# Small work of a hybrid block kernel moved by a few places against the weight stream

### What is the reference?

```python
def token_mixer(xn, w_in, ...):          # DEPTH 1, SEQ 256, D_MODEL 2048, head dim 128
    proj = jnp.einsum('btd,dc->btc', xn, w_in)     # 7168 columns + 16
    sb_q, sb_k, sb_v, dn_qkv, dn_z, dn_b, dn_a = jnp.split(proj, offs, axis=-1)
    o_sb = stick_breaking_attention(...)           # 8 heads
    ...
    dn_qkv = jax.nn.silu(causal_dwconv(dn_qkv, dn_conv_w))
    dq, dk, dv = jnp.split(dn_qkv, 3, axis=-1)
    q = l2norm(_heads(dq, DN_HEADS))
    k = l2norm(_heads(dk, DN_HEADS))
    ...
    o_dn = gated_delta_rule(q, k, v, g, beta)      # 8 heads
    o_dn = rmsnorm(o_dn, dn_out_gain) * jax.nn.silu(dn_z)
    return jnp.einsum('btc,cd->btd', concatenate([o_sb, o_dn]), w_out)

def stick_breaking_attention(q, k, v):
    ...
        z = einsum(q, k) * scale
        log_beta = jax.nn.log_sigmoid(z)
        log_1m = jnp.where(valid, jax.nn.log_sigmoid(-z), 0.0)
        later = lax.cumsum(log_1m, axis=3, reverse=True) - log_1m
        att = jnp.where(valid, jnp.exp(log_beta + later), 0.0)
        outs.append(einsum(att, v))

def gated_delta_rule(q, k, v, g, beta):
    ...
    L = jnp.where(strict, einsum(k_beta, k) * decay, 0.0)
    T_mat = triangular_solve(eye + L, eye)
    u, w = T_mat @ v_beta, T_mat @ (k_beta * exp(g))
    # then a scan over the chunks with the state S

def reference(x, ...):
    m = token_mixer(rmsnorm(h, ln_mix_pre), ...)
    h = h + rmsnorm(m, ln_mix_post)
    f = conv_ffn(rmsnorm(h, ln_ffn_pre), ...)      # D_FF 5632, causal conv of width 3, GELU gate
    h = h + rmsnorm(f, ln_ffn_post)
```

### What was edited?

Seven places or orders are changed, and no arithmetic. The last of the six convolved groups does its four convolution tiles at places 1, 4, 7, 10 of the group in place of 1, 3, 5, 8, and its Silu at 12 in place of 11 (place 108, was 107). The square root of the key norms goes from the batch's place 16 to place 5 (42 and 108, was 53 and 119), directly behind the norms. The store of the diagonal blocks is issued after one place's worth less of weight prefetch, and no weight chunk is issued between the stores and the loads back. In the first round of attention heads the cumulative-sum matmul, the product with the values, the norm and the transposes all come one place sooner.

```diff
--- before.py
+++ after.py
@@ -46,8 +46,8 @@
 
 GROUP_TILE = [8, 0, 16, 12, 4, 20, 32, 36, 40, 44]
 CONV_GROUPS = 6
-SILU_AT = [10, 9, 10, 12, 12, 11]
-CONV_AT = [(3, 5, 7, 9)] + [(1, 3, 5, 7)] * 2 + [(1, 4, 7, 10)] * 2 + [(1, 3, 5, 8)]
+SILU_AT = [10, 9, 10, 12, 12, 12]
+CONV_AT = [(3, 5, 7, 9)] + [(1, 3, 5, 7)] * 2 + [(1, 4, 7, 10)] * 3
 
 
 def token_banks(g):
@@ -71,7 +71,6 @@
         PLACE["spread", _b, _g] = _l + 32 + _g
         PLACE["turn", _b, _g] = _l + 36 + _g
     PLACE["store", _b] = _l + 6
-    PLACE["k_root", _b] = _l + 16
     for _i in range(BASE):
         PLACE["row", _b, _i] = _l + 17 + _i
     for _i in range(2 * LEVELS):
@@ -84,7 +83,7 @@
     PLACE["dm", BH + _i] = 92 + _i
 PLACE["dexp", 0], PLACE["dexp", 1] = 39, 98
 SB_PLACE = 174
-for _r, (_s, _c, _a, _o) in enumerate(((174, 10, 19, 24), (199, 9, 14, 19))):
+for _r, (_s, _c, _a, _o) in enumerate(((174, 9, 18, 23), (199, 9, 14, 19))):
     for _i in range(BH):
         PLACE["z", BH * _r + _i] = _s + _i // 2
         PLACE["sp", BH * _r + _i] = _s + 2 + _i
@@ -284,13 +283,12 @@
                          gate_rows.rearrange("(a n) t -> a (n t)", a=1).to_broadcast([P, HEADS * T])
                          ).then_inc(s("dm_in"), 16)
             for b in range(BATCHES):
-                follow(PLACE["store", b] + 1)
+                follow(PLACE["store", b])
                 sp.wait_ge(s("low_ready"), 2 * b + 2)
                 for i in range(NBLK):
                     rows_ = slice(i * BASE, (i + 1) * BASE)
                     sp.dma_start(scratch[b].rearrange("p (u i) -> p u i", i=BASE)[rows_], ltri[rows_, :, rows_]
                                  ).then_inc(s("scratch_in"), 16)
-                follow(PLACE["store", b] + 6)
                 sp.wait_ge(s("scratch_in"), 16 * NBLK * (b + 1))
                 for jh in range(2):
                     rows_ = slice(jh * BASE // 2, (jh + 1) * BASE // 2)
@@ -611,7 +609,7 @@
                             nc.scalar.activation(kd[:, u // 2, :], tile, ACT.Copy, scale=c_(KE, 8 * b + u))
                         ins = nc.scalar.activation(qa[:, u, :], tile, ACT.Square, accum_out=c_(KK, 8 * b + u))
                     ins.then_inc(s("kt_sb"), 1)
-                follow(PLACE["k_root", b])
+                follow(PLACE["low", b, 1])
                 act_e.wait_ge(s("k_norm"), b + 1)
                 nc.scalar.activation(col[:, KN, block_n(b)], col[:, KN, block_n(b)], ACT.Sqrt).then_inc(s("k_root"), 1)
                 for g in range(2):
```

### What did one profiled run look like?

One profiled execution on the slowest core, in us unless ns is written; L12 is line 12 of the kernel. 1 busy time (PEld: TensorE's weight loads), 2 busy tenths in 40 slices (PEclk: granted clock), 3 DMA queues, 4 the chain that ended last, 5 costly groups with the idle time before them and its releaser, 6 DMA issues.

```text
span 1240.1 us, 20177 instructions
## 1 busy us (share of the span) xinstructions
PE 1224.6 (99%) x6650; PEld 1050.4 (85%) x6650; DVE 871.8 (70%) x1637; ACT 736.8 (59%) x1468; POOL 193.5 (16%) x245
## 2 busy tenths in 40 slices
PE   9999999999999999999999999999999999999997
PEld 6788998898888888888888888888888888888886
DVE  5888767744445755888887887887888875555554
ACT  7777566645777545666556656656655554444542
POOL 1130111011203100022322222222232220000000
PEclk9999999999999999999999999999999999999999
DMA  9657434733433654455555555555555565555551
GB/s 375 252 187 223 152 120 120 248 111 137 168 137 136 221 189 166 170 187 186 173 200 191 184 190 183 199 174 198 197 175 203 173 234 203 191 187 201 196 177 68
DMA packets 35909, 228.91 MB, mean 185 GB/s; under 512 B 6528, under 2 KB 6928, under 8 KB 9232
## 3 DMA queue, kind: packets, MB, share of 16 engines
q1 hardware_dynamic: 34560, 225.60, 51.6%
q10 hardware_dynamic: 1296, 2.61, 0.6%
HBM read 225.96 MB, written 2.24 MB: 184 GB/s over the span
## 4 chain that ended last, share of the span: by engine, by line
PE 92%; DVE 3%; ACT 2%; DMA 2%; issue 1%; SPq 0%; POOL 0%; DVEq 0%; ACTq 0%; POOLq 0%
PE bank L1358 35%; PE bank L1362 18%; PE bank L1384 10%; PE bank L1385 10%; PE bank L1386 10%; DMA arena<-in_x_tok 2%; DVE w_lo L901 1%; PE bank L1503 1%; PE bank L1478 1%; PE bank L1496 1%; PE bank L1463 1%; ACT w_hi L464 1%; PE bank L1661 1%; PE bank L1659 1%; PE bank L1660 1%
## 5 line engine op out<-in xcount | busy, mean ns | idle before, releaser
L901 DVE TENSOR_TENSOR w_lo<-raw,w_hi 128x512 fp32r<-128x512 f32 x816 | 567.1, 716 | 262.7 <-ACT w_hi L464 260.8
L464 ACT ACTIVATE w_hi<-raw 128x512 fp32r<-128x512 f32 x816 | 502.7, 630 | 351.2 <-PE bank L1358 177.4
L1358 PE MATMUL bank<-xhl,w_hi 128*128 128x512 f32 x2044 | 658.8, 398 | 3.9 <-DVE xhl L1203 1.7
L1362 PEld LDWEIGHTS bank<-xhl,w_lo 128*128 128x128 f32 x2044 | 384.2, 188 | 88.0
L1362 PE MATMUL bank<-xhl,w_lo 128*128 128x256 f32 x2044 | 402.1, 278 | 0.0
L1358 PEld LDWEIGHTS bank<-xhl,w_hi 128*128 128x128 f32 x2044 | 316.5, 189 | 5.7 <-issue 2.1
L1384 PE MATMUL bank<-w_hi,ffn_act 128*128 128x512 f32 x336 | 130.7, 389 | 0.0
L1385 PE MATMUL bank<-w_lo,ffn_act 128*128 128x512 f32 x336 | 130.7, 389 | 0.0
L1386 PE MATMUL bank<-w_hi,ffn_act 128*128 128x512 f32 x336 | 130.7, 389 | 0.0
L434 POOL TENSOR_TENSOR arena<-arena,token_scale 128x256 f32<-128x256 f32 x88 | 78.1, 901 | 301.1 <-DVE arena L906 192.5
L1279 DVE SCALAR_TENSOR_TENSOR arena<-arena,fcw 128x256 f32<-128x256 f32 x176 | 85.3, 485 | 23.9 <-DVE arena L1276 1.5
(11 more groups left out here) (238 smaller groups left out, 985.0 us busy)
## 6 DMA issues: line engine op xcount, KB each, us to landing
raw<-in_wts SPq DMA_DIRECT2D x203, 1024.0 KB, 4.7
xfeat<-in_x SPq DMA_DIRECT2D x4, 512.0 KB, 8.5
arena<-in_x_tok SPq DMA_DIRECT2D x1, 2048.0 KB, 19.6
xfeat<-in_x_tok SPq DMA_DIRECT2D x1, 2048.0 KB, 9.2
arena<-base_rows SPq DMA_DIRECT2D x4, 512.0 KB
out_y<-xfeat SPq DMA_DIRECT2D x8, 256.0 KB, 2.0
arena<-gate_rows SPq DMA_DIRECT2D x1, 1024.0 KB, 4.2
arena<-in_post_gains ACTq DMA_DIRECT2D x1, 1024.0 KB, 5.1
```

Of the source, the lines that this page charges most:

```text
L464: nc.scalar.activation(w_hi[:, i % RING, :], raw[:, slot, quarter * PIECE:(quarter + 1) * PIECE], ACT.Copy).then_inc(hi_ready, 1)
L901: V.tensor_tensor(w_lo[:, i % RING, :], raw[:, slot, quarter * PIECE:(quarter + 1) * PIECE], w_hi[:, i % RING, :].bitcast(f32), ALU.subtra ...
L1358: return M(ps[j][:, :], w_hi[:, r % RING, kk * P:(kk + 1) * P], xhl[:, k, :, :].rearrange("p a t -> p (a t)"), start=(k == 0), stop=(k == ...
L1362: return M(ps[j][:, 0:T], w_lo[:, r % RING, kk * P:(kk + 1) * P], xhl[:, CHUNK_K * q + kk, 0, :], start=False, stop=False, skip_group_chec ...
```

### How long did it take before?

| what | value |
|---|---|
| median of 3 runs | 1242.02 us (1241.90 to 1245.13) |
| profiled execution, its own time | 1242.02 us |
| profiled execution, span | 1240.1 us |
| TensorE busy | 1224.6 us, 99% |
| VectorE busy | 871.8 us, 70% |
| ScalarE busy | 736.8 us, 59% |
| GpSimd busy | 193.5 us, 16% |
| DMA, queue of the weight stream | 225.60 MB, 51.6% of 16 engines |
| granted TensorE clock, all slices | 9 (90% or more of full speed) |

### What was predicted before the run?

The prediction took TensorE, busy 99% of the span, as the bound. It summed 1.4 + 0.4 + 1.2 - 0.8 = +2.2 us and, allowing for GpSimd's rough spans, said 1243.9 us against 1242.0, range 1240.8 to 1246.2.

### What happened to the run time?

Run time went up by 1.2%.

The changed kernel takes 1257.28 us (median of 5 runs, 1256.75 to 1258.82) against 1242.02 us: 15.3 us slower by the medians. The ratio, taken over all the executions, is 1.0116 with a 95% interval of 1.0102 to 1.0130. The profiled execution took 1256.88 us, its span is 1255.0 us.

The account below looks back on a forecast made before the run.

Parts of the forecast that it names:

- The Sqrt ahead of the bank copies: Convolved groups: Sqrt with table load before bank-freeing copies makes TensorE wait 0.4 us more in first batch, 1.4 in second.
- The mask wait: Attention part: cumulative-sum matmul, one place earlier, waits about 1.2 us for the first mask, which follows VectorE's softplus.
- The 0.82 us wait of the second round: Attention part: transposes one place earlier give VectorE time to free the second round's bank, saving 0.8 us.
- unfavourable case: Delayed bank release and mask waits both come out double, added waits spread to later heads: 1246.5 us.

### Why was the prediction wrong?

**Main cause.** Moving weight chunks behind the small round trip of the diagonal blocks through DRAM (two in the first batch of heads, one in the second) costs most of the 15.3 us. With the old DMA order alone put back in the changed kernel it took 1247.0 us in place of 1257.3; the kernel before with the new DMA order alone took 1255.3 in place of 1242.45. In the changed kernel the chunk that used to go out before 82 us went out at 93.17 us, behind the stores, their landing and both block loads, and took 14.13 us to land, behind the two block loads (1 MB): from 98 to 104 us the DMA engines moved 174 GB/s at a full share, right after 369 GB/s. ScalarE stood 11.25 us for it, the Silu of the third group came late, and TensorE stood 7.46 us and then ran at the 1.2 GHz level until about 119 us, 9.8 us lost in all in that stretch: 7.5 us of wait, and 2.3 us that fit the 4.1 us from 114.9 to 119 us worked at half the clock (half of it, 2.05 us). Of the rest of the 14.9 us by which the span grew, 0.8 us were there before this stretch, 2.9 were lost in the second batch and 1.4 in the attention part.

**The step that failed** is "the store and block loads end a little sooner and the weight chunks start a few microseconds later; no wait of TensorE hangs on either". The prediction put this at nothing and gave no row for it. The stores and loads did not end sooner: the stores began at 85.11 us (84.71 before) and the loads at 91.78 (91.16 before). The chunk's delay was 11 us, not a few: 3.2 us until the diagonal blocks were ready, 5.2 us to issue the eight stores (0.6 us each), 1.5 us more until the last had landed, 1.4 us for the two loads. The lengths were there to be read before: the eight stores occupied 84.71 to 89.89 us, and the next chunk went out at 89.93. And a wait of TensorE does hang on the chunk, by way of ScalarE: ScalarE splits a chunk's pieces up to six pieces ahead of TensorE, and the Silu whose result TensorE transposes stands two places ahead of it, behind that splitting in ScalarE's order. That slack is short: with only the second of the two chunks behind the loads and the first where it had been, the kernel took 1250.6 us and TensorE waited 5.8 us for the same Silu.

**Late issue or a full queue?** Both, the queue more. With the order as changed but the block loads of the first batch cut to an eighth of their bytes (the rest of the blocks left at zero), the kernel took 1247.2 us, 3.7 us over the kernel before, against 12.8 us over it with full loads; and part of the 3.7 us was lost in the second batch, whose loads were full. With both chunks issued at 91.3 us, 10 us late but ahead of the loads, they came in time and the Silu started on time (table load at 103.09 against 103.21 us), but the next chunk, now behind the loads, held ScalarE up for 5.28 us and the kernel took 1249.7 us. The loads were no slower than before the change, when a chunk behind them took 17.5 us to land and nobody waited for it; what changed is which chunk stood there. The Trainium skill, page "DMA: Bandwidth & Descriptors", section "Queues, rings and completion order", says that each DMA engine takes the descriptors of one issuing queue in the order of its ring. These runs agree: the chunks issued ahead of the loads at 91.3 us were there when ScalarE came to them, the first within 5.3 us, the one behind the loads took 14.1 us.

**The Sqrt ahead of the bank copies**, with a convolution tile moved beside it, was forecast to cost 0.4 us in the first batch and 1.4 us in the second. The trace bears out the mechanism, the second size a little less: the first bank addition moved from 86.40 to 87.20 us, TensorE waited 0.4 us there (2.6 us less the 2.2 us of the second batch), and the wait in the second batch grew from 1.18 to 2.23 us, by 1.05 us. VectorE's addition in the first batch, and ScalarE and TensorE in the second:

```profile
87.20 0.42 DVE L904 TENSOR_TENSOR arena<-bank,half 128x256 f32<-128x256 f32 x1
```

```profile
211.06 1.28 ACT L513 ACT_TABLE_LOAD   x1
...
213.43 1.28 ACT L614 ACT_TABLE_LOAD   x1
...
215.36 0.36 ACT L468 ACTIVATE half<-bank 128x256 f32<-128x256 f32 x1
...
217.23 0.47 PE L1356 MATMUL bank<-xhl,w_hi 128*128 128x512 f32 x1 [2.23 <-DVE arena L904]
```

The Sqrt's table load of 1.28 us stands between the Silu and the first bank copy. What the forecast left out is that a wait of 2.2 us can be followed by a stretch at a low clock: from 217 to 221 us the granted clock was 0.71 in the changed kernel, and the second batch lost 2.9 us up to the last inverse product, where with the old DMA order and the same 2.2 us wait it lost 1.1 us. So the wait's length alone doesn't explain the low clock, and what else decides it stays open. Alone in the kernel before, the early Sqrt gave 1242.9 us, a ratio of 1.0000 (0.9991 to 1.0009), and in the profile a loss of 0.9 us: the Sqrt as the main cause of the 15.3 us is out. The Trainium skill, page "ScalarE: Activation LUTs", section "What ACT_TABLE_LOAD costs", gives about 1283 ns for the load; the trace shows 1.28 us.

**The attention part** was forecast as 1.2 us for the mask, less 0.8 us. TensorE's two waits there after:

```profile
346.34 0.70 PE L1594 MATMUL bank<-arena 128*128 128x256 f32 x2 [0.89 <-POOL arena L383]
...
363.48 0.46 PE L1605 MATMUL bank<-arena 128*128 128x128 f32 x2 [0.87 <-ACT arena L492]
```

The mask wait came, at 0.89 us. A second one of 0.87 us was overlooked: the product with the values, one place sooner, now waits for ScalarE to empty the banks of the token projection (L492). The 0.82 us wait of the second round went, as forecast. From the last inverse product to the last attention scores the changed kernel lost 1.4 us, where 0.4 us was forecast for this part; these moves were not run by themselves. With the DMA order put back, the rest of the change measured +4.6 us (1247.0 against 1242.45), where +2.2 us was forecast for it. In that profile TensorE was 2.8 us late after the attention part, near the 2.2 us, but partly by luck: the second batch cost less than forecast (1.1 against 1.4 us) and the attention part more (1.4 against 0.4 us). Another 1.4 us came at about 500 us, at a low clock that the forecast had no place for. The prediction's own figures don't quite meet either: 1242.0 + 2.2 is 1244.2 and not 1243.9 us, and its unfavourable case of 1246.5 us lies outside its range.

### What carries over to other kernels?

When a prefetch stream shares a DMA queue with a small round trip, count the delay of what is moved behind it as the wait for the data to be stored, the issues, the landing and the traffic of the loads, and compare it with the moment at which the first engine in the pipeline, not the last, needs the data. Before judging a moved transfer harmless, look for the consumer that is due soonest on that first engine: here a Silu two places ahead of TensorE, not the weights themselves. The round trip may have delayed a chunk all along without harm, so ask which chunk stands behind it and who needs that one. A TensorE wait of a few microseconds can cost more than its length, so look at what the clock does after it.

### What did the runs show of the hardware?

- Behind two loads of 512 KB each, in 4 KB rows spread to all partitions, the whole DMA side was slow: 174 GB/s at a share of 1.05 against 369 GB/s at 0.91 a moment later. A chunk behind them took 14.1 us (17.5 us in the kernel before), against a median of 4.7 us.
- The stall was paid twice: 7.5 us of wait, then matmuls at a granted clock of 0.50 for 4 us and more. After a wait of 2.2 us the clock fell in the changed kernel (0.71 from 217 to 221 us) and stayed at 1.00 in the one with the old DMA order.
- Cutting those loads to an eighth brought the stretch from 94 to 104 us from 172 to 284 GB/s.
